# The first projection in eight banks of 512 columns, its dots a tile ahead, and c spread on the chip

**Profiler page.** One profiled execution on the slowest core, in us unless ns is written; L12 is line 12 of the kernel. 1 busy time (PEld: TensorE's weight loads), 2 busy tenths in 40 slices (PEclk: granted clock), 3 DMA queues, 4 the chain that ended last, 5 costly groups with the idle time before them and its releaser, 6 DMA issues.

```text
span 485.5 us, 5817 instructions; the slowest of 8 cores (469.5 to 485.5 us)
## 1 busy us (share of the span) xinstructions
PE 433.7 (89%) x2123; PEld 341.3 (70%) x2123; DVE 350.1 (72%) x622; ACT 228.3 (47%) x322; POOL 12.6 (3%) x28
## 2 busy tenths in 40 slices
PE   0666789999999999999999999999995999999964
PEld 0666788999999788557666665766443788887743
DVE  3676877765897955999987748654435789887864
ACT  2533322143517796533234242243135796866761
POOL 5000400000000000000000000000000000000000
PEclk9989977799999999999999998879998899999997
DMA  7995068420544607999689898837599799999951
GB/s 226 334 335 172 26 172 250 133 74 24 137 129 135 164 31 188 302 329 329 172 273 311 229 309 268 267 122 250 157 289 334 209 320 335 337 303 326 333 192 44
DMA packets 30413, 107.65 MB, mean 222 GB/s; under 512 B 3376, under 2 KB 4272, under 8 KB 30384
## 3 DMA queue, kind: packets, MB, share of 16 engines
q1 hardware_dynamic: 30384, 107.28, 71.2%
HBM read 106.74 MB, written 0.52 MB: 221 GB/s over the span
## 4 chain that ended last, share of the span: by engine, by line
PE 73%; DVE 13%; DMA 6%; issue 3%; ACT 3%; SPq 0%; DVEq 0%; ACTq 0%
PE PS L1065 19%; PE PS L931 12%; PE PS L1048 11%; PE PS L1281 5%; DMA RAWU<-units 5%; PE PS L1127 5%; PE PS L989 4%; PE PS L1106 3%; PE PS L954 3%; DVE WM L1316 3%; DVE SQA L1335 3%; PE PS L1115 2%; PE PS L865 2%; ACT HH L570 2%; PE PS L966 1%
## 5 line engine op out<-in xcount | busy, mean ns | idle before, releaser
L1065 PE MATMUL PS<-RAWU,OWNH 128*128 128x512 f32 x128 | 61.3, 611 | 0.5 <-DVE GM L1674 0.5
L865 PE MATMUL PS<-HH,HIU 128*128 128x342 f32 (+1 forms) x96 | 34.4, 358 | 25.2 <-DVE HL L1353 24.6
L758 ACT ACTIVATE PT<-PS 128x512 f32<-128x512 f32 (+1 forms) x32 | 16.6, 543 | 72.1 <-PE PS L1115 72.1
L362 DVE TENSOR_TENSOR LOU<-RAWU,HIU 128x1024 fp32r<-128x1024 f32 x35 | 41.8, 1221 | 9.3 <-ACT HIU L356 9.0
L356 ACT ACTIVATE HIU<-RAWU 128x1024 fp32r<-128x1024 f32 x37 | 38.1, 1054 | 9.6 <-DMA RAWU<-units 9.4
L1316 DVE CUSTOM_DVE_ANT_0 MP<-MP,CROW,COLS 128x1024 f32<-128x1024 f32 x24 | 30.2, 1281 | 12.5 <-DMA MP<-mod_rest 12.3
L865 PEld LDWEIGHTS PS<-HH,HIU 128*128 128x128 f32 x96 | 20.5, 214 | 26.5 <-issue 16.0
L1065 PEld LDWEIGHTS PS<-RAWU,OWNH 128*128 128x128 f32 x128 | 22.9, 194 | 20.2 <-issue 19.2
L1127 PEld LDWEIGHTS PS<-V,PT 128*128 128x128 f32 x208 | 28.2, 202 | 8.5 <-issue 7.7
L865 PE MATMUL PS<-HH,LOU 128*128 128x342 f32 (+1 forms) x96 | 33.5, 349 | 0.0
L865 PE MATMUL PS<-HL,HIU 128*128 128x342 f32 (+1 forms) x96 | 33.2, 346 | 0.0
(11 more groups left out here) (285 smaller groups left out, 976.3 us busy)
## 6 DMA issues: line engine op xcount, KB each, us to landing
RAWU<-units SPq DMA_DIRECT2D x119, 512.0 KB, 9.1
MP<-mod_rest SPq DMA_DIRECT2D x24, 512.0 KB, 8.1
RAWX<-units SPq DMA_DIRECT2D x21, 512.0 KB, 9.2
WM<-mod SPq DMA_DIRECT2D x16, 512.0 KB, 8.4
XT<-x_turned SPq DMA_DIRECT2D x8, 512.0 KB, 12.6
RAWU<-mod_rest SPq DMA_DIRECT2D x8, 512.0 KB, 6.2
BM<-b_merge SPq DMA_DIRECT2D x3, 512.0 KB, 7.8
CROW<-c_row SPq DMA_DIRECT2D x1, 512.0 KB, 7.0
```

Source lines behind the costliest of these rows:

```text
L362: dve.tensor_tensor(low_half(name), raw(name), high_half(name).bitcast(F32), ALU.subtract).then_inc(s["lx_lo" if u not in LOWS else "w_lo" ...
L865: ins = pe.matmul(PS[:, bank, 0:n], w[:, k % 4, cs], h[:, k, a:a + n], start=(k == 0 and i == 0), stop=(k == KT - 1 and i == 2))
L1065: last = pe.matmul(out, h[:, k, :], w[:, i, :], start=(k == 0), stop=(k == nk - 1))
```

**Timings so far.**

| | before |
|---|---|
| time, median of 3 runs | 488.02 us (487.36 to 489.67) |
| profiled execution: its own time | 487.22 us |
| span of the slowest core (all: 469.5 to 485.5) | 485.5 us |
| TensorE (PE) busy | 433.7 us, 89% |
| VectorE (DVE) busy | 350.1 us, 72% |
| ScalarE (ACT) busy | 228.3 us, 47% |
| GpSimd (POOL) busy | 12.6 us, 3% |
| moved by DMA | 107.65 MB, mean 222 GB/s |
| dots of w_mod for scale and shift, line 1316 | 16, 1278 ns each |

**Task.**

```python
mod = (c @ w_mod + b_mod)[:, None, :]
sh1, sc1, g1, sh2, sc2, g2 = jnp.split(mod, 6, axis=-1)
h = rms_norm(x, norm_mix) * (1.0 + sc1) + sh1
u = h @ w_in                     # u_conv, u_q, u_kv, u_gate, u_lx, u_lg
# u_lx (512 columns) feeds the recurrent branch: causal conv of width 4,
# two block-diagonal gates, a linear scan over all tokens
```

**Modification.** c is loaded once, to one partition. Two products with a row of ones spread it into banks 6 and 7, and ScalarE copies it to CROW. The weights of u_lx are cut by k first, so that two units (all four channel tiles) serve four k-tiles; the first is loaded ahead of x. VectorE makes the dot of tile k+1 before HL of tile k, and also the low halves of lx2 and lx3, which GpSimd made. u_lx takes eight banks of 512 columns: three channel tiles go along with the k-tiles (THIRD_AT lags the third), the fourth follows, with the norm's small products between. The shift's row is one product over 256 channels with the last 128 columns of HH as the stationary side, copied and turned back by four products. The masks and the low half of vc come later on VectorE; the constants of the decay (lam) earlier. Two semaphores of the last norm are shared with the norm before.

```diff
+        C = at("C", [1, D], F32, 116.125)
+        LXT = at("LXT", [P, CC, S], F32, 128.125)
+        BT = at("BT", [P, HW], F32, 152.15625)
...
+            sp.dma_start(C[:], c_d.unsqueeze(0)).then_inc(s["c_loaded"], 16)
...
-            sp.dma_start(CROW[:], c_d.partition_broadcast(P)).then_inc(s["c_loaded"], 16)
             for k in range(KT):
                 load_mod0(k)
+                if k == 0:
+                    load_unit("lx0")
                 load_x(k)
-                if k in (0, 3):
-                    load_unit(f"lx{k // 3}")
-            load_unit("lx2")
-            load_unit("lx3")
+                if k in (2, 4, 5):
+                    load_unit(f"lx{k - 1 if k == 2 else k - 2}")
...
-            make_low(pool, "lx2")
-            make_low(pool, "lx3")
...
+            act.wait_ge(s["c_mm"], 1)
+            act.activation(CROW[:], PS[:, 6:8, :], ACT.Copy).then_inc(s["c_ready"], 1)
+            hi("lx0")
...
-            act.wait_ge(s["rs_mm"], 1)
-            act.activation(RSB[:, 6 * P:S], PS[:, 7, 0:2 * P], ACT.Copy).then_inc(s["rs_out"], 1)
-            act.wait_ge(s["rs_mm"], 2)
-            act.activation(RSB[:, 0:6 * P].rearrange("p (b t) -> p b t", t=P), PS[:, 0:6, HW - P:HW], ACT.Copy).then_inc(s["rs_out"], 1)
+            for h in range(2):
+                act.wait_ge(s["rs_mm"], h + 1)
+                act.activation(RSB[:, h * HW:(h + 1) * HW], PS[:, 6, :], ACT.Copy).then_inc(s["rs_out"], 1)
...
+            act.wait_ge(*unit_used("lx3"))
+            act.activation(BT[:].rearrange("p (a b) -> p a b", a=2), PS[:, 0:2, 0:2 * P], ACT.Copy).then_inc(s["beta_in"], 1)
...
-            def lx_products(bank, c, k, span):
-                a, n = span
-                wh, wl = halves(f"lx{2 * (c // 2) + k // 4}", 4)
+            def lx_products(c, b, k):
+                wh, wl = halves(f"lx{2 * (k // 4) + c // 2}", 4)
                 cs = slice(c % 2 * P, (c % 2 + 1) * P)
                 for i, (w, h) in enumerate(((wh, HH), (wl, HH), (wh, HL))):
-                    ins = pe.matmul(PS[:, bank, 0:n], w[:, k % 4, cs], h[:, k, a:a + n],
+                    ins = pe.matmul(PS[:, 2 * c + b, :], w[:, k % 4, cs], h[:, k, b * HW:(b + 1) * HW],
                                     start=(k == 0 and i == 0), stop=(k == KT - 1 and i == 2))
                 return ins
-            SPANS = [(0, PW), (PW, PW), (2 * PW, PW)]
+            pe.wait_ge(s["c_loaded"], 16)
+            pe.wait_ge(s["const_set"], 1)
+            for h in range(2):
+                last = pe.matmul(PS[:, 6 + h, :], ONES[0:1, :], C[:, h * HW:(h + 1) * HW], start=True, stop=True)
+            last.then_inc(s["c_mm"], 1)
+            THIRD_AT = [(), (), (0, 1, 2), (3,), (), (4, 5), (6,), (7,)]
             for k in range(KT):
                 if k % 4 == 0:
-                    wait_unit(pe, f"lx{k // 4}")
+                    wait_unit(pe, f"lx{2 * (k // 4)}")
                 pe.wait_ge(s["h_lo"], k + 1)
                 for c in range(2):
-                    for b in range(3):
-                        ins = lx_products(3 * c + b, c, k, SPANS[b] if b < 2 else (2 * PW, PW - 2))
+                    for b in range(2):
+                        lx_products(c, b, k)
+                for k2 in THIRD_AT[k]:
+                    if k2 % 4 == 0:
+                        wait_unit(pe, f"lx{2 * (k2 // 4) + 1}")
+                    for b in range(2):
+                        ins = lx_products(2, b, k2)
             ins.then_inc(s["lx_mm"], 1)
-            def lx_bank(bank, c, b):
-                for k in range(KT):
-                    if k % 4 == 0:
-                        wait_unit(pe, f"lx{2 + k // 4}")
-                    ins = lx_products(bank, c, k, SPANS[b])
-                    if (c, b) == (3, 2) and k % 4 == 3:
-                        ins.then_inc(s["w_mm"], 1)
-                return ins
-            lx_bank(6, 2, 0)
+            def spread_rs(h):
+                for j in range(4 * h, 4 * h + 4):
+                    last = pe.matmul(PS[:, 6, (j % 4) * P:(j % 4 + 1) * P], RSTD[:, j:j + 1].to_broadcast([P, P]), IDENT[:], start=True, stop=True)
+                last.then_inc(s["rs_mm"], 1)
             pe.wait_ge(s["const_set"], 1)
             pe.wait_ge(s["sq_added"], KT - 1)
             for j in range(NB):
-                last = pe.matmul(PS[:, 7, j:j + 1], SQA[:, j * P:(j + 1) * P], ONES[:, 0:1], start=True, stop=True)
+                last = pe.matmul(PS[:, 6, j:j + 1], SQA[:, j * P:(j + 1) * P], ONES[:, 0:1], start=True, stop=True)
             last.then_inc(s["ss_mm"], 1)
-            pe.wait_ge(s["ident_made"], 1)
-            pe.wait_ge(s["x_rstd"], 1)
-            for j in (6, 7, 0, 1, 2, 3, 4, 5):
-                out = PS[:, 7, (j - 6) * P:(j - 5) * P] if j >= 6 else PS[:, j, HW - P:HW]
-                last = pe.matmul(out, RSTD[:, j:j + 1].to_broadcast([P, P]), IDENT[:], start=True, stop=True)
-                if j in (7, 5):
-                    last.then_inc(s["rs_mm"], 1)
-            pe.wait_ge(s["rs_out"], 1)
-            lx_bank(7, 2, 1).then_inc(s["lx_mm"], 1)
+            for k in range(KT):
+                lx_products(3, 1, k)
+                if k == 3:
+                    pe.wait_ge(s["ident_made"], 1)
+                    pe.wait_ge(s["x_rstd"], 1)
+                    spread_rs(0)
+                if k == 5:
+                    pe.wait_ge(s["rs_out"], 1)
+                    spread_rs(1)
+            pe.wait_ge(s["rs_out"], 2)
+            for k in range(KT):
+                ins = lx_products(3, 0, k)
+            ins.then_inc(s["lx_mm"], 1)
+            pe.wait_ge(s["sh_lo"], 1)
             pe.wait_ge(s["lx_ev"], 1)
-            lx_bank(0, 3, 0)
-            lx_bank(1, 3, 1).then_inc(s["lx_mm"], 1)
-            pe.wait_ge(s["sh_lo"], 1)
-            pe.wait_ge(s["lx_ev"], 5)
-            for c in range(2):
-                for k in range(KT):
-                    for i, w in enumerate(halves(f"lx{k // 4}", 4)):
-                        ins = pe.matmul(PS[:, 7, 2 * c:2 * c + 2], w[:, k % 4, c * P:(c + 1) * P], HH[:, k, S:NW],
+            for k in range(KT):
+                for n in range(2):
+                    for i, w in enumerate(halves(f"lx{2 * (k // 4) + n}", 4)):
+                        ins = pe.matmul(PS[:, n, 0:2 * P], HH[:, k, NW - P:NW], w[:, k % 4, :],
                                         start=(k == 0 and i == 0), stop=(k == KT - 1 and i == 1))
-                    if c and k % 4 == 3:
+                    if k % 4 == 3:
                         ins.then_inc(s["w_mm"], 1)
-            pe.wait_ge(s["hl_pad"], 1)
-            lx_bank(2, 2, 2).then_inc(s["lx_mm"], 1)
-            lx_bank(6, 3, 2)
+            def turn_beta():
+                pe.wait_ge(s["beta_in"], 1)
+                for c in range(CC):
+                    last = pe.matmul(PS[:, 1, 2 * c:2 * c + 2], BT[:, c * P:(c + 1) * P], IDENT[:, P - 2:P], start=True, stop=True)
+                last.then_inc(s["beta_mm"], 1)
...
-            pe.wait_ge(s["lx_ev"], 4)
+            pe.wait_ge(s["lx_ev"], 3)
+            pe.wait_ge(s["hl_pad"], 1)
+            turn_beta()
             chan("kc", full(3))
             lru_gate(0, 0)
...
                                   ALU.mult).then_inc(s[signal], 1)
-            for k in range(KT):
-                mod0_row(k)
-                scale_col(k)
-                if k == 0:
-                    low("lx0")
-                if k == 3:
-                    low("lx1")
+            def lx_out_scaled(c):
+                scaled(LXT[:, c, :], PS[:, 2 * c:2 * c + 2, :], 0, S, "lx_ev", 2)
+            mod0_row(0)
+            scale_col(0)
+            low("lx0")
+            h_low(0)
+            mod0_row(1)
+            scale_col(1)
+            for k in range(1, KT):
+                if k + 1 < KT:
+                    mod0_row(k + 1)
+                    scale_col(k + 1)
                 h_low(k)
-                if k in (2, 4, 6):
-                    add_squares(k // 2)
+                if k in (3, 5, 6):
+                    add_squares(k - 2 if k == 3 else k - 3)
+                if k in (2, 4, 5):
+                    low(f"lx{k - 1 if k == 2 else k - 2}")
             for k in range(4, KT):
                 add_squares(k)
+            lam = col("lam", 0, CC)
+            link(dve.tensor_scalar(SPT[0], lam, -1.0, None, ALU.mult))
+            dve.tensor_tensor(SPT[1], lam, SPT[0], ALU.max).then_inc(s["lam_abs"], 1)
             link(dve.tensor_scalar(NEGB, col("valid", 0, NB), -1.0, -NEG, ALU.add, ALU.mult))
+            mod0_row(KT)
             dve.wait_ge(s["ss_mm"], 1)
-            link(dve.tensor_scalar(RTMP, PS[:, 7, 0:NB], 1.0 / D, EPS, ALU.mult, ALU.add))
+            link(dve.tensor_scalar(RTMP, PS[:, 6, 0:NB], 1.0 / D, EPS, ALU.mult, ALU.add))
             dve.reciprocal(RTMP, RTMP).then_inc(s["x_recip"], 1)
-            for k in range(3):
+            for k in range(1, 5):
                 mod0_row(KT + k)
             dve.wait_ge(s["lx_mm"], 1)
```

(91 more changed lines are left out.)

**Estimate beforehand.** TensorE was taken to bound nearly everything after the front: products to 50 us, plus 3, 11, 4 and 2 to 70, plus 4 and 2 put kc near 76, 19 us earlier; 2 us might return, giving 471 us, range 464 to 479.

**Effect.** Change in run time: -3.7%.

The changed kernel takes 469.38 us (median, 469.07 to 470.01); the kernel before took 487.69 us beside it. The ratio is 0.9625, with a 95% interval of 0.9586 to 0.9664: 18.3 us faster. The profiled execution of the changed kernel has a span of 467.3 us on its slowest core (core 4; it was core 5 at 485.5 us before). Executions in which one die ran longer at a lower clock are left out of all times and ratios.

The account below looks back on a forecast made before the run.

Parts of the forecast that it names:

- The shift's row: Before kc: as 32 products of 256 columns, estimated at 4 us, plus 2 us for the copy and the turning.
- the opened loop: In the k loop: the dot runs a tile ahead, opening the serial loop that included 28.9 us of waiting for scaling.
- the larger work for each k-tile: In the k loop: TensorE gets 144 products of 512 columns in place of 144 of 342, taking 33 us.
- The last subtraction near 40 us: End of the k loop: VectorE, with about 2.8 us for each tile and seven passes of 1.2 us, gets there.
- The sum up to kc, 76 us: Front: k loop's products end at 50 us, later work reaches 70, shift's row brings kc near 76, 19 us earlier.
- The width: u_lx products: by columns a 512 takes about 230 ns, against 158 ns for a 342 at the full clock.
- The 2 us to be given back in VectorE's busier middle: After kc starts: masks moved there, and some waits there or on DMA, may give back 2 us.
- The forecast of 489 us: Other side: VectorE and later shift and kc loads hold TensorE, later stages take back the rest; slower had chance 0.02.

**Why the prediction was right, and which steps missed.**

**The time.** 471 us was forecast, with 464 to 479; it is 469.38. The main cause is that TensorE now does in the k loop, in time in which it used to wait for HL, what it used to do behind the loop. Its idle time in the loop fell from 8.5 to 2.9 us (medians of the cores, here and below), though it computes three channel tiles there in place of two, and from the end of the last HL to the first product of kc (the next projection) it took 42.9 us before and 27.1 after. The first HL starts 2.4 us earlier and the loop is 1.8 us longer, and kc starts 17.0 us earlier, at 76.1 us for 93.1 (medians of stages add up only nearly). Of the 15.8 us saved behind the loop, 42 products of the third tile at 234 ns are 9.8; TensorE's idle time there also fell, from 3.3 to 1.4 us, and its granted clock rose from 0.82 to 0.97. In the 105 us from kc on nothing of it is lost: TensorE is busy for 103.9 in both kernels.

**What fills the idle time.** I put the opened loop (dot, scaling and subtraction one after another) first, and the larger work for each k-tile second. In the changed kernel the runs turn this round. With the third channel tile's 48 products put behind the k loop it loses 7.6 us at kc (9.9 by the ratio), and TensorE idles 8.7 us in the loop again. With the dots back in their own turn it loses 1.9 us at kc (4.4 by the ratio). With both, kc starts 9.9 us later. In the kernel before, the opened loop alone brings kc 9.0 us forward: there the loop itself becomes shorter, 24.4 us for 33.6, and the idle time in it falls to 2.5 us. So the two parts are two ways to the same idle time, and what each is worth depends on the kernel in which it is measured.

**The last subtraction near 40 us.** This step failed. The last HL starts at 47.7 us in place of 48.5, and ends at 48.8 us on the profiled core. I had summed VectorE's own work, and left out its waits. Until 34.3 us it waits 5.9 us in all for tiles of w_mod. Then comes ScalarE, which takes its work in order: squares and weight halves stand ahead of the last two scalings, and the squares wait 6.04 and 4.11 us for VectorE's adding, so from the sixth HL (35.7 us) to the eighth it is 11.9 us. The kernel before with the dots ahead alone, whose ScalarE does the last two scalings first, takes 5.4 us for these two turns; it has its last HL at 39.9 us and gains 8.6 us. Its VectorE makes two low halves less in the loop, and no run changed the order on ScalarE alone. That its 39.9 us is near the figure that I had given for the changed kernel is chance. The opened loop moves the last HL by 8.6 us there (48.5 to 39.9) and by 2.4 in the changed kernel (50.1 to 47.7), and kc by 9.0 and 1.9.

**The sum up to kc, 76 us.** It came out at 76.05 us on the profiled core, by errors that cancel. The first product was put near 14 us and came at 13.80. The k loop was put at 50 us and the sums of squares began at 53.88: after the late last HL TensorE still had 18 products to do, and then waited 0.5 us for VectorE's additions of squares. From there to the shift's row I took 20 us, and it took 16.56: sums of squares 1.92 for 3, spreading the norm 2.1 for 4, the 48 products of the fourth tile with their clock dip 12.5 for 13. The shift's row, copy and turning took 5.6 us (3.82, 0.61, 1.03 and waits) for 6.

**The width.** 512 columns at 234 ns (7.02 us for 30) against 342 at 158 ns (11.34 us for 72) is the same time by the column, as I took it: 192 products at 234 ns are 44.9 us, 288 at 158 ns 45.5. By this pace the wide banks gain by what they allow, three tiles in the loop, and not by themselves; no run changed the width alone.

**The shift's row.** The mechanism held: with two-column products for all four tiles the kernel loses 9.4 us by the ratio, and the 72 products behind take 12.86 to 14.17 us in place of 11.47; kc itself starts 5.1 us later. That run has 64 such products and the kernel before had 32, so its loss is more than what the change gained by the row. In the kernel before, the 48 products of 342 columns behind the row took 9.96 us on the profiled core; at 158 ns they are 7.6, so 2.4 us were the clock's, and the row itself took 6.15 for 5.6 now. That is some 2.9 us, an estimate, of the 7.1 at kc (17.0 less 9.9) that neither the third tile nor the dots explain.

**c.** With c loaded repeated on every partition again (512 KB) the first HL starts 1.6 us later, but kc only 0.5 us; the ratio can't tell the two kernels apart.

**What was feared.** The 2 us to be given back in VectorE's busier middle did not show, which is more than the 1.6 us between forecast and result. The late loads for the shift did hold TensorE, but for little: on three of the eight cores it waits 1.0 to 1.9 us before the shift's row, and the chain up to kc passes there through the load of a tile of w_mod (8.18 to 10.64 us, and 7.29 on a fourth core that does not wait). On the core with the wait of 1.9 us the row then took 5.59 us in place of 3.82, at a granted clock of 0.69. The forecast of 489 us made of this did not come.

**What is left.** With the third tile behind the loop and the dots in their own turn, kc still starts 7.1 us earlier than before. By stages: the first HL starts 2.9 us earlier, the loop is 4.2 us longer, and what stands behind it takes 34.7 us for 42.9, with 0.8 us idle for 3.3 and a clock of 1.00 for 0.82. Some 3.7 us of it (7.1 less 2.9 for the row and 0.5 for c) were isolated by no run. One part shows in the chain of the kernel before, behind its last HL:

```profile
49.44 3.35 DVE SQA L1335
...
52.82 3.31 DVE SQA L1335
```

These two additions of squares ran while GpSimd made its two low halves (49.15 to 55.03 us), and the four additions took 9.28 us together. In the changed kernel VectorE makes these halves, and the four additions behind its last HL take 5.00 us. The order of the loads and of ScalarE's work and the clock (0.69 from 60 to 70 us before, 0.97 after) are the rest; none of them was tried alone.

**What to carry to other kernels.**

When the bottleneck engine waits in a loop for inputs that come at another engine's pace, look first for work on the same inputs that now stands behind the loop, and make room for it. In the changed kernel taking that work out of the loop again costs 7.6 us at kc, and slowing the inputs again 1.9; in the kernel before, faster inputs alone gave 9.0. Either fills the same waits. When a loop between two engines is opened, read the in-order queue of each for what else stands ahead of the critical step. A product of two columns on the bottleneck engine costs its time and also the clock of what follows; turned round, so that the wide side moves, it took 5.6 us with its copy and turning, and the products behind it ran at the full pace.

**What the runs showed of the hardware.**

TensorE's clock fell while it issued without a pause: 64 products of 128x2 took 12.55 us, 111 ns apart at first and 213 ns once the granted clock had fallen to 0.50. 32 products of 256 columns took 3.82 us on the profiled core, 119 ns each, with the granted clock at 1.00 in that stretch. The start of a kernel has the same two paces though the records there show a granted clock of 1.00: most of the first twelve 512-column products came 427 ns apart, those from 19.85 us on 235 ns. So in the first stretch the distance between products tells more than the granted clock of the records.

An addition on VectorE (128x1024, float32, two tiles in) took 1.22 us. While GpSimd worked on a 128x1024 tile of its own, one took up to 3.40 to 3.43 us, on all eight cores of the kernel before; in the changed kernel, whose GpSimd is idle then, none took more than 1.23 us. No run moved GpSimd's work alone.
